# A decoder layer with a gated recurrence: PE's loop over the token blocks written out

**Profile.** The page is one execution under the profiler, slowest core; times in us unless marked ns, Lnnn a source line. Parts: engine busy times, 40 slices in busy tenths (PEclk is TensorE's granted clock), DMA queues, the critical chain, the costliest instruction groups (busy, mean ns, idle before and its releaser), DMA issues. The chain is left out here.

```text
span 1762.8 us, 29839 instructions
## 1 busy us (share of the span) xinstructions
PE 1534.3 (87%) x11358; PEld 1166.5 (66%) x11358; DVE 668.8 (38%) x1386; ACT 560.2 (32%) x1217; POOL 71.6 (4%) x94
## 2 busy tenths in 40 slices
PE   2899999999768888888888879979948999999966
PEld 2899999999657676676676667835534544455422
DVE  3433232111157466565655626414342111111116
ACT  6211111111144465465465452013311111111104
POOL 0000000000001100100110100000010000000011
PEclk9899999999877798888888889989968999999988
DMA  3311111222105045135236205523339999999955
GB/s 122 67 48 39 45 54 59 95 91 88 67 1 123 10 115 123 39 86 123 52 73 158 61 23 168 192 66 148 150 133 416 369 367 365 367 364 373 362 221 236
DMA packets 230948, 267.01 MB, mean 151 GB/s; under 512 B 147504, under 2 KB 193328, under 8 KB 217536
## 3 DMA queue, kind: packets, MB, share of 16 engines
q1 hardware_dynamic: 226240, 248.73, 42.8%
q0 software_dynamic: 4608, 16.78, 2.4%
HBM read 185.79 MB, written 79.69 MB: 151 GB/s over the span
## 5 line engine op out<-in xcount | busy, mean ns | idle before, releaser
L346 PE MATMUL proj_ps<-xh,wh 128*128 128x348 f32 x864 | 279.8, 324 | 7.9 <-DVE wl L395 7.9
L346 PE MATMUL proj_ps<-xh,wl 128*128 128x348 f32 x864 | 279.3, 323 | 0.0
L346 PE MATMUL proj_ps<-xl,wh 128*128 128x348 f32 x864 | 278.9, 323 | 0.0
L1719 PE MATMUL hh_ps<-w_gu,xT 128*128 128x512 f32 x512 | 228.4, 600 | 3.1 <-DMA w_gu<-in_e_up 3.1
L1719 PEld LDWEIGHTS hh_ps<-w_gu,xT 128*128 128x128 f32 x512 | 96.5, 193 | 112.5 <-issue 108.9
L346 PEld LDWEIGHTS proj_ps<-xh,wh 128*128 128x128 f32 x864 | 163.4, 189 | 8.2 <-DVE wl L395 8.2
L346 PEld LDWEIGHTS proj_ps<-xl,wh 128*128 128x128 f32 x864 | 163.7, 189 | 0.0
L346 PEld LDWEIGHTS proj_ps<-xh,wl 128*128 128x128 f32 x864 | 163.5, 189 | 0.0
L395 DVE TENSOR_TENSOR wl<-w_in_sb,wh 128x1024 fp32r<-128x1024 f32 x36 | 44.1, 1226 | 298.7 <-ACT wh L357 298.7
L1517 PE MATMUL h_ps<-wout,ms 128*128 128x512 f32 x256 | 114.4, 602 | 9.9 <-DMA aside<-in_c_aside 9.9
L1736 PE MATMUL y_ps<-w_dn,hT 128*128 128x512 f32 x256 | 115.3, 593 | 1.2 <-DVE y L1860 1.2
(11 more groups left out here) (315 smaller groups left out, 2416.2 us busy)
## 6 DMA issues: line engine op xcount, KB each, us to landing
w_gu<-in_e_gate SPq DMA_DIRECT2D x32, 1024.0 KB, 6.9
w_gu<-in_e_up SPq DMA_DIRECT2D x32, 1024.0 KB, 9.5
w_dn<-in_e_down SPq DMA_DIRECT2D x32, 1024.0 KB, 12.2
x_slots<-cT SPq DMA_DIRECT2D x48, 512.0 KB, 7.0
w_in_sb<-in_w_in SPq DMA_DIRECT2D x36, 512.0 KB, 3.9
xr<-x_slots SPq DMA_DIRECT2D x32, 512.0 KB, 13.3
y_rows<-y SPq DMA_DIRECT2D x32, 512.0 KB, 12.8
bias<-in_c_bias SPq DMA_DIRECT2D x8, 1088.0 KB, 5.8
```

The source lines that it names most:

```text
L346: last = pe.matmul(ps[:, u, g, 0:GROUP], a[:, u, k], b[:, k, cols], start=(k == 0 and a is wh and b is xh), stop=(k == KD - 1 and b is xl))
L1719: last = pe.matmul(ps_h[:, u % 2].rearrange("p a f -> p (a f)"), xT[:, u % 2, k], w[:, u, :, k], start=(k == 0), stop=(k == KD - 1))
```

**Starting point.**

- median of three runs: 1760.02 us (1758.44 to 1768.93)
- the profiled execution: 1764.77 us, its span 1762.8 us
- PE busy: 1534.3 us (87%), 11358 matmuls
- DVE, ACT, POOL busy: 668.8 us (38%), 560.2 us (32%), 71.6 us (4%)
- granted clock of PE, mean: 0.92
- stretch of the mixing stage: from about 480 to 1050 us

**Reference program.**

```python
def step(S, inp):                      # RWKV7, for each head a 64 x 64 state S
    r_t, w_t, k_t, v_t, a_t, b_t = inp
    sa = jnp.einsum('bhij,bhj->bhi', S, a_t)
    S = S * w_t[:, :, None, :] + sa[..., None] * b_t[:, :, None, :] + v_t[..., None] * k_t[:, :, None, :]
    return S, jnp.einsum('bhij,bhj->bhi', S, r_t)
...
_, y = lax.scan(step, S0, (to_t(r), to_t(decay), to_t(k), to_t(v), to_t(-kk), to_t(kk * a)))
...
s_band = jnp.einsum('bnqhgd,bnkhd->bnhgqk', qb, k_band).astype(jnp.float32) * scale + bias_band[None]
...
probs = p / (jnp.sum(p, axis=-1, keepdims=True) + jnp.exp(sink - m))
o = jnp.einsum('bnhgqk,bnkhd->bnqhgd', probs.astype(v.dtype), v_all)
```

**Modification.** PE's loop over blocks 1 to 7 becomes a Python loop, so that its program holds seven copies of the body, with constants where the register stood. The loops of ACT, DVE, GpSimd and SyncE stay.

```diff
             key_sums(0)
             key_norms(0)
             body(0, first=True)
-            with pe.Fori(1, NBLK - 1) as i:
+            for i in range(1, NBLK - 1):
                 body(i)
             body(NBLK - 1, last_block=True)
```

**Predicted.** PE's order was taken to set each block's length in the mixing stage; six seams at 3.73 us make 22.4 us, so 1760.0 - 22.4 = 1737.6 us, expected as 1738 us, range 1730 to 1747.

**After the run.** Run time went down by 1.1%.

The changed kernel takes 1745.58 us in the median (20 runs, 1728.81 to 1778.83) against 1763.05 us (20 runs, 1758.12 to 1768.93) for the kernel before; the ratio is 0.989 with an interval of 0.9874 to 0.9906, so 1.1% or some 19 us less. Ratios here use fast runs alone, which leaves out the six slowest of these 20 runs of the changed kernel, while medians and ranges keep every run (the two medians lie 17.5 us apart). What follows reads the profiled executions, 1764.77 us before (span 1762.8) and 1742.19 us after (span 1740.4).

The account below looks back on a forecast made before the run.

Parts of the forecast that it names:

- The seam: On PE between two blocks of the mixing stage: without the jump back, each seam gives 3.73 us, six give 22.4 us.
- The added code: Six more copies of the block for PE: no pauses expected, since the already written-out last block shows none of its own.
- The size: Whole kernel: 6 x 3.73 = 22.4 us off the mixing stage, with nothing in parallel covering it, giving 1737.6 us.
- The milder rival: Granted clock falls when PE's pauses vanish, eating part of the gain: about 1750 us; chance of within 1%: 0.16.
- The rival that fresh code arrives late in every block, near 1790 us,: In PE's dense small matmuls each such block loses some 5 us more than it gains; slower by over 1%: 0.04.
- The other engines' loops: DVE and ACT keep their jumps; neither shows a pause at the seam that PE doesn't cause; no time given.

**Why the prediction was right, and what it left out.**

**The seam: right, and the main cause.** The forecast was that PE's 4.3 to 4.7 us of idleness at each of the six jumps back of its loop would go, that 1.75 us of it would turn into a wait for DVE's last multiplication, and that a seam would give 3.73 us, 22.4 us for all six. The trace after shows the first score matmul (L982) 0.59 us after the last transposes of the old block instead of about 5 us, the wait of 1.75 us before the next transposes (L990) at each seam, and 3.52 us per seam where it had been 7.02 to 7.47 us: 22.3 us in six seams. PE's idle time at its own jumps, 22.3 us of it gone, is the main cause of the faster kernel. With a pause of 4.31 us put back by a wait at each seam of the written-out kernel (7.08 us from transposes to L990) the time grew by 23.9 us for 24.9 us of seams. Such sums hold only roughly: a shorter pause (2.87 us, 12.2 us more at the seams) went with some 19 us more of time than written-out blocks took on the same chip, and two jumps left in, 7.4 us at the seams, with none.

**The cause of the pause: the jump back over a long body.** With two blocks per turn PE paused only at the two jumps that were left, 8.9 us in all, and not at the seams inside a turn, where waits take their numbers from the same register. With jumps over a single instruction at each seam it did not pause at all. The count of instruction packets goes with the long jumps alone: 83 with six, 71 with two, 66 or 67 with none and 67 with twelve short ones, so each long jump costs two to three packets more (16 / 6 and 4 / 2). In time they fit as well: at each of the six jumps an instruction packet of 16 KB moved during the pause, and PE went on 1.33 to 1.64 us after it was through. The Trainium skill, "Runtime: NRT & Kernel Launch", section "Instruction fetch mechanics", says that a taken branch whose target lies outside the pages held by the sequencer must wait for a fetch of that page; the packets and the 26.8 us of pauses in this case's trace agree. The Trainium skill, "Advanced Engine Details and Errata", section "Control Flow Timing", gives an unconditional branch about 51 ns and a compare-and-branch about 108 ns; by that an engine feels a short jump little. With two jumps over one instruction at each seam the trace agrees: the first score matmul came 0.59 us after the last transposes, as without them.

**The added code: half right.** The forecast held that six more copies of the block cost nothing in fetches, because the last block, already written out, showed no pauses. The traffic did not grow, it fell from 1.36 to 1.10 MB. But written-out blocks do show pauses inside rows of matmuls that wait for nothing, 2.7 us in one profile of the changed kernel and 6.0 us in another, up to 3.36 us at a time; the loop's profile has one of 0.66 us. They are waits for code: in the mixing stage of eight traces all 23 of them over 0.45 us ended 1.21 to 1.62 us after an instruction packet was through, as the pauses at the jumps did. Why the packet came late at these places and not at others is open. Of the six in the two profiles of the changed kernel five fell where the zero fills kept the DMA engines 0.85 to 0.96 busy, in windows of 3 to 6 us around them, and the sixth just behind such a stretch. The last block has no such transfers (a share of 0.01), so it was a poor witness. The fills are not needed for it, though: one pause of 0.79 us, with ACT and DVE written out too, came at a DMA share of 0.02.

**The size: a little too large.** The sum gave 22.4 us. The ratio of 0.989 is 19 us (17 to 22), the medians of all 20 runs differ by 17.5 us, and a second comparison of the same two kernels gave a ratio of 0.9915, 15 us. Two terms of the sum were off. New code was put at nothing and its late arrival takes 2.7 to 6.0 us in the two profiles, where the loop loses 0.7 us in this way. And the time between the seams was taken as fixed, while it goes with the granted clock: at the seven blocks of the first pair, block 1 ran 6.2 us shorter between the seams than with the loop and blocks 2 to 7 together 6.3 us longer. That these cancel, and the profiled pair so differs by just 22.4 us of span, is luck. How much of the missing 3 to 7 us each of them accounts for is not shown.

**The milder rival, a granted clock that falls when the pauses vanish and leaves about 1750 us: not borne out.** In the second comparison, 10 runs against 23 on one chip, the mean granted clock is 0.921 for both kernels, and from 535 to 1037 us, in the mixing stage, the profiled pair has 0.86 before and 0.87 after. What grew is the spread. The changed kernel's 20 runs have clocks from 0.902 to 0.935 and times from 1728.8 to 1778.8 us, and among them 0.01 less clock goes with some 14 us more (a straight line through the 20); the loop's runs lie between 1758.1 and 1768.9 us.

**The rival that fresh code arrives late in every block, near 1790 us,** did not come: its mechanism is there, but at a few us in the whole run instead of some 5 us lost in each block.

**The other engines' loops: right.** With ACT and DVE written out too, a seam took 3.41 us instead of 3.52 us, and the time was 1743.6 us, the same within the interval.

**Open.** Why the clock was even in four blocks of the loop's one profile is not settled. A pause alone does not do it: with 4.31 us of waiting at each seam and no jump the clocks ran from 0.77 to 0.94 and the kernel took 1771.3 us, some 10 us more than the loop, though its seams hold only 2.6 us more. In several traces the slowest block is also the one with a long pause inside its matmuls (3.36 us, clock 0.82; 2.19 us, clock 0.76), but in the first profile of the changed kernel the slowest block (0.80) has one of only 0.69 us, as the loop's slowest (0.76) has one of 0.66 us. In both of these the clock stays at its lower level for 27 us, from 1.6 and 1.2 us after the pause. Against a simple link stand the kernel with short jumps, where the same stretch of 27 us has no such pause before it, and the kernel with the 2.87 us wait, whose longest pause (2.76 us) is in a block at 0.86 and not in its lowest (0.78). That one brings the other is a guess.

**What to carry to other kernels.**

Look in the waits of an engine for a pause that nothing released, repeated once per turn of a loop with a long body, and count it against the jumps: written out, it goes down to the next real wait at that seam, which an already written-out turn of the same body shows in advance. A partial unroll takes a matching share of the pauses away with less code. The list of instruction packets tells a pause for code from others: here PE went on some 1.2 to 1.6 us after a packet was through. A body of few instructions gives no such gain, and the loops of engines beside the path can stay.

**What was not expected of the hardware.**

- Written-out code moved fewer instruction bytes than the loop: 1.10 MB in 67 packets against 1.36 MB in 83.
- Rows of matmuls without any wait were cut by pauses of up to 3.36 us in written-out code, each ended 1.21 to 1.62 us after a 16 KB instruction packet was through; five of the six in the two profiles of the changed kernel fell where the DMA engines were 0.85 to 0.96 busy.
- Written-out blocks of the same work ran at granted clocks from 0.76 to 0.97, 54.8 to 66.5 us between their seams with ACT and DVE written out too, and in another order in a second profile of the changed kernel, where the loop kept 0.87 in four blocks running but had 0.76 in its first. A low stretch lasts: in the slowest block with ACT and DVE written out the clock stood near 0.5, the lower of its two levels (1.2 GHz), from 800 to 835 us.
